# A decoder layer on eight cores: TensorE, ScalarE and VectorE calls ahead of the FFN in another order

**Trace summary.** How to read it: one execution, slowest core, us unless ns; L and a number is a source line. 1 busy time by engine, 2 the same in 40 slices (tenths; PEclk the granted TensorE clock), 3 DMA queues, 4 the chain that set the end, 5 groups by cost and what they waited for, 6 DMA issues and landing times.

```text
span 415.8 us, 6959 instructions; the slowest of 8 cores (413.3 to 415.8 us)
## 1 busy us (share of the span) xinstructions
PE 401.4 (97%) x2688; PEld 355.6 (86%) x2688; DVE 314.8 (76%) x605; ACT 261.8 (63%) x451; POOL 17.4 (4%) x39
## 2 busy tenths in 40 slices
PE   7989999999999999989999999999999999999993
PEld 3868777778986877767999999999999999999992
DVE  2897949999999988789997777777777776555503
ACT  4962869988839689999776444544545446444301
POOL 1020111230000002000000000000000000000000
PEclk9989999999999999999999999999999999999997
DMA  7973754461004333229864655655556547664002
GB/s 204 325 241 104 301 162 124 146 229 41 2 1 135 120 101 98 84 71 315 268 213 145 196 169 197 201 172 184 171 187 189 174 157 199 185 188 127 2 0 102
DMA packets 18864, 64.76 MB, mean 156 GB/s; under 512 B 2492, under 2 KB 2780, under 8 KB 18832
## 3 DMA queue, kind: packets, MB, share of 16 engines
q1 hardware_dynamic: 15840, 55.48, 42.5%
q0 software_dynamic: 2704, 8.66, 6.2%
q10 hardware_dynamic: 288, 0.18, 0.2%
HBM read 63.10 MB, written 1.34 MB: 155 GB/s over the span
## 4 chain that ended last, share of the span: by engine, by line
PE 81%; ACT 10%; DVE 4%; DMA 2%; issue 1%; SPq 0%; DVEq 0%; ACTq 0%
PE bank L612 23%; PE bank L613 23%; PE bank L614 23%; PE bank L650 6%; PE bank L696 4%; DMA head<-in_head 2%; ACT s_p L1090 2%; ACT s_p L1097 2%; PE bank L669 1%; DVE xsq L1361 1%; DVE wx_lo L1341 1%; DVE x_lo L1354 1%; ACT L1090 1%; ACT L1062 1%; ACT qq L1044 1%
## 5 line engine op out<-in xcount | busy, mean ns | idle before, releaser
L999 ACT ACTIVATE w_hi<-w_raw 128x1024 fp32r<-128x1024 f32 (+1 forms) x76 | 78.8, 1037 | 86.5 <-PE bank L614 86.5
L1347 DVE TENSOR_TENSOR w_lo<-w_raw,w_hi 128x1024 fp32r<-128x1024 f32 (+1 forms) x76 | 90.5, 1190 | 14.5 <-ACT w_hi L999 14.5
L612 PE MATMUL bank<-u_hi,w_hi 128*128 128x260 f32 x352 | 99.6, 283 | 0.6 <-DVE u_lo L1852 0.6
L613 PE MATMUL bank<-u_lo,w_hi 128*128 128x260 f32 x352 | 99.4, 282 | 0.0
L614 PE MATMUL bank<-u_hi,w_lo 128*128 128x260 f32 x352 | 99.3, 282 | 0.0
L612 PEld LDWEIGHTS bank<-u_hi,w_hi 128*128 128x128 f32 x352 | 66.2, 188 | 1.0 <-DVE u_lo L1852 1.0
L614 PEld LDWEIGHTS bank<-u_hi,w_lo 128*128 128x128 f32 x352 | 66.3, 188 | 0.0
L613 PEld LDWEIGHTS bank<-u_lo,w_hi 128*128 128x128 f32 x352 | 66.1, 188 | 0.0
L612 PE MATMUL bank<-x_hi,wx_hi 128*128 128x512 f32 (+2 forms) x160 | 61.0, 381 | 1.0 <-DVE wx_lo L1341 1.0
L613 PE MATMUL bank<-x_lo,wx_hi 128*128 128x512 f32 (+2 forms) x160 | 56.4, 353 | 0.0
L614 PE MATMUL bank<-x_hi,wx_lo 128*128 128x512 f32 (+2 forms) x160 | 56.2, 351 | 0.0
(11 more groups left out here) (233 smaller groups left out, 665.5 us busy)
## 6 DMA issues: line engine op xcount, KB each, us to landing
w_raw<-in_units SPq DMA_DIRECT2D x70, 512.0 KB, 4.3
w_raw<-in_units SPq DMA_DIRECT2D x16, 448.0 KB, 3.9
xrow<-in_x_tok POOLq DMA_DIRECT2D x12, 512.0 KB, 4.7
head<-in_head SPq DMA_DIRECT2D x8, 512.0 KB, 11.0
xo<-in_xl SPq DMA_DIRECT2D x4, 516.0 KB, 3.9
raw_a<-in_xh SPq DMA_DIRECT2D x4, 512.0 KB, 10.5
raw_b<-in_xh SPq DMA_DIRECT2D x4, 512.0 KB, 9.3
hT<-in_xl POOLq DMA_DIRECT2D x1, 1040.0 KB, 6.2
```

What stands on the lines that cost most here:

```text
L612: MM(out, wh, xh, start=first, stop=False)
L613: MM(out, wh, xl, start=False, stop=False)
L999: A(dst[:, 0:m], raw(n)[:, 0:m], ACT.Copy).then_inc(whi_ready, 1)
L1347: TT(dst[:, 0:m], raw(n)[:, 0:m], hi[:, 0:m], ALU.subtract).then_inc(w_ready, 1)
```

**Old kernel.**

- median of 3 runs: 419.42 us (419.41 to 419.92)
- the profiled execution, its own time: 417.6 us
- its span on the slowest core (core 5): 415.8 us (413.3 to 415.8 over the cores)
- mean granted TensorE clock, core 5: 0.990
- TensorE matmul busy: 401.4 us (97%)
- VectorE busy: 314.8 us (76%)
- ScalarE busy: 261.8 us (63%)
- shares of the chain that ended last: PE 81%, ACT 10%, DVE 4%, DMA 2%

**Task.**

```python
def _layer(x, mode, ck, cv, conv_prefix, h0, ...):
    u = _rmsnorm(x, g_mix)
    z = u @ w_in + b_in
    q, k, v, xb, yb = jnp.split(z, [512, 640, 768, 1280], axis=-1)
    attn = _attn_prompt(q, k, v, sinks)          # window 128, sinks, ALiBi; with a cache for the sample
    xc, nconv = _causal_conv(xb, conv_prefix, conv_w, conv_b)          # width 4
    r = sigmoid(block_diag(xc, w_a) + b_a); ig = sigmoid(block_diag(xc, w_i) + b_i)
    a = exp(-8 * r * softplus(-lam))
    h_t = a_t * h_(t-1) + sqrt(1 - a_t**2) * (ig * xc)_t               # a scan over 2048 positions
    mix = concat([attn, h * gelu(yb)])
    h = x + mix @ w_out + b_out
    gate, up = split(_rmsnorm(h, g_ffn) @ w_ffn_in)                    # 1024 -> 2 x 2816
    y = h + (silu(gate) * up) @ w_ffn_out                              # then a last RMSNorm
```

**Change tried.** The calls of the three engines stand in another order up to the output projection. The calls themselves, their semaphores, the loads and the tiles are the same. The diff, cut in the middle of ScalarE's and VectorE's part; lines that begin with `---` name the engine:

```diff
  --- TensorE, input projection
   gates(0)
   x_step(1, 3)
   x_step(1, 4)
-  along(1)
   gates(1)
   x_step(1, 5)
+  along(1)
+  gates(2)
   x_step(1, 6)
-  gates(2)
   x_step(1, 7)
   gates(3)
   x_step(2, 0)
   x_step(2, 1)
   gates(4)
   x_step(2, 2)
+  along(3)
+  gates(5)
   x_step(2, 3)
-  gates(5)
   x_step(2, 4)
-  along(3)
+  x_step(2, 5)
   gates(6)
-  x_step(2, 5)
+  along(2)
   x_step(2, 6)
-  along(2)
   x_step(2, 7)
+  gates(7)
   x_step(3, 0)
-  gates(7)
   x_step(3, 1)
   x_step(3, 2)
   x_step(3, 3)
  --- TensorE, from there to the output projection
   x_step(3, 5)
   x_step(3, 6)
   x_step(3, 7)
+  x_step(4, 0)
   gates(8)
-  x_step(4, 0)
   x_step(4, 1)
   x_step(4, 2)
-  gates(9)
   x_step(4, 3)
   x_step(4, 4)
   x_step(4, 5)
+  gates(9)
   x_step(4, 6)
   gates(10)
   x_step(4, 7)
   gates(11)
   in_unit(0)
+  in_unit(1)
   gates(12)
-  in_unit(1)
   in_unit(2)
   gates(13)
   scores(0)
   gates(14)
   in_unit(3)
   gates(15)
+  in_unit(4)
   scores(1)
-  in_unit(4)
   in_unit(5)
+  smp_scores()
   probs_T(0, 0)
-  smp_scores()
   gates(16)
+  in_unit(6)
   probs_T(0, 1)
-  in_unit(6)
   gates(17)
   probs_T(1, 0)
   scores(2)
-  values_T()
   probs_T(1, 1)
   gates(18)
   in_unit(7)
   gates(19)
+  values_T()
   smp_probs_T()
+  smp_attend()
   scores(3)
   attend(0)
-  smp_attend()
   in_unit(8)
   probs_T(2, 0)
   in_unit(9)
+  attend(1)
   probs_T(2, 1)
-  attend(1)
   probs_T(3, 0)
   attend(2)
+  out_unit(0, 0, 2)
   probs_T(3, 1)
-  out_unit(0, 0, 2)
   out_unit(1, 0, 2)
+  out_unit(2, 0, 2)
   attend(3)
-  out_unit(2, 0, 2)
   out_unit(3, 0, 2)
   out_unit(0, 2, 4)
   out_unit(2, 2, 4)
  --- ScalarE, start
   x_tile(0)
   split_wx(0)
+  split_wx(1)
+  x_tile(1)
   x_square(0)
-  x_tile(1)
-  split_wx(1)
+  x_tile(2)
   x_square(1)
-  lam_exp()
-  x_tile(2)
   split_wx(2)
   x_square(2)
   x_tile(3)
+  x_square(3)
   split_wx(3)
-  x_square(3)
+  split_wx(4)
   x_tile(4)
-  split_wx(4)
+  split_wx(5)
   x_tile(5)
-  split_wx(5)
   x_square(4)
+  x_square(5)
+  x_square(6)
   x_tile(6)
   split_wx(6)
-  x_square(5)
+  x_square(7)
+  split_wx(7)
+  lam_exp()
   x_tile(7)
-  split_wx(7)
-  x_square(6)
-  x_square(7)
   x_tile(8)
   x_tile(9)
   x_tile(10)
   x_tile(11)
+  stds(0)
   x_tile(12)
-  stds(0)
-  x_tile(13)
   rows(0)
   keep_along(0)
-  x_tile(14)
+  x_tile(13)
   rows(1)
...
  --- ScalarE, gates of block 1 and what follows
   rows(12)
   stds(3)
+  x_tile(24)
   x_tile(25)
+  keep_along(2)
   x_tile(26)
+  decay(6)
   x_tile(27)
-  keep_along(2)
-  decay(6)
   x_tile(28)
+  decay(7)
   x_tile(29)
-  decay(7)
   x_tile(30)
+  root(1)
   x_tile(31)
-  root(1)
   z_copy(3)
   decay(8)
   decay(9)
...
  --- ScalarE, attention
   decay(11)
   root(2)
   in_read_unit(0)
+  in_read_unit(1)
   decay(12)
-  in_read_unit(1)
   in_read_unit(2)
   decay(13)
   decay(14)
+  exps(0)
   in_read_unit(3)
-  exps(0)
   decay(15)
+  norms(0)
+  in_read_unit(4)
   root(3)
-  in_read_unit(4)
-  norms(0)
   exps(1)
   probs_T(0)
+  decay(16)
   in_read_unit(5)
-  decay(16)
   norms(1)
   probs_Tb(0)
   in_read_unit(6)
   probs_Tb(1)
   decay(18)
   exps(2)
+  decay(19)
   in_read_unit(7)
-  decay(19)
-  gelu_square(1)
   root(4)
   smp_hi()
+  attn_hi(0)
+  gelu_square(1)
   norms(2)
   exps(3)
-  attn_hi(0)
   gelu(0)
+  split(10)
   probs_T(2)
-  split(10)
   norms(3)
+  attn_hi(1)
   probs_Tb(2)
-  attn_hi(1)
+  split(11)
   gelu(1)
-  split(11)
+  lru_hi(0)
   probs_T(3)
   split(12)
+  in_read_unit(8)
   attn_hi(2)
+  gelu_square(2)
   probs_Tb(3)
-  lru_hi(0)
   split(13)
-  in_read_unit(8)
-  gelu_square(2)
+  lru_hi(1)
   in_read_unit(9)
+  gelu(2)
+  gelu_square(3)
   attn_hi(3)
-  gelu_square(3)
-  gelu(2)
-  lru_hi(1)
   gelu(3)
   split(14)
   lru_hi(2)
  --- VectorE, start
   dve.wait_ge(vec_in, 16)
+  setup_1b()
+  setup_1()
   x_tile(0)
   split_wx(0)
-  setup_1()
+  split_wx(1)
   x_tile(1)
-  split_wx(1)
   x_tile(2)
   split_wx(2)
   x_tile(3)
   split_wx(3)
-  setup_1b()
+  add_squares(0, 2, 2, 4)
+  split_wx(4)
   x_tile(4)
-  split_wx(4)
   x_tile(5)
+  x_tile(6)
   split_wx(5)
-  add_squares(0, 2, 2, 4)
-  x_tile(6)
-  split_wx(6)
-  x_tile(7)
-  split_wx(7)
   add_squares(4, 6, 2, 8)
   add_squares(0, 4, 2, 8)
   add_last_squares()
+  split_wx(6)
+  split_wx(7)
+  x_tile(7)
   x_tile(8)
-  x_tile(9)
   rstds(0)
   setup_2()
   z_block(0)
+  x_tile(9)
   tap(0)
+  taps(0, 1)
+  tap(1)
   x_tile(10)
-  taps(0, 1)
+  taps(1, 1)
+  taps(0, 2)
+  taps(1, 2)
+  taps(0, 3)
   x_tile(11)
-  taps(0, 2)
   x_tile(12)
-  taps(0, 3)
-  tap(1)
   x_tile(13)
-  taps(1, 1)
+  rstds(1)
+  tap(2)
...
  --- VectorE, attention
   tap(12)
   tap(13)
   taps(12, 1)
-  taps(12, 2)
   taps(13, 1)
   gated(10)
-  taps(12, 3)
   taps(13, 2)
+  taps(12, 2)
+  z_own()
   tap(14)
   gated(11)
-  tap(15)
   taps(14, 1)
   taps(14, 2)
+  tap(15)
+  taps(12, 3)
   taps(13, 3)
-  z_own()
   taps(15, 1)
+  taps(15, 2)
   taps(14, 3)
-  taps(15, 2)
   taps(15, 3)
   scan(2)
   softmax_1(0)
   gated(12)
   gated(13)
+  recips(0)
   tap(16)
   taps(16, 1)
   gated(14)
-  recips(0)
   softmax_1(1)
   taps(16, 2)
   gated(15)
   tap(17)
+  smp_query()
   taps(16, 3)
   tap(18)
+  taps(17, 1)
+  taps(18, 1)
   tap(19)
-  taps(17, 1)
+  taps(19, 1)
   taps(17, 2)
-  taps(18, 1)
-  taps(19, 1)
-  smp_query()
-  taps(17, 3)
   taps(18, 2)
   taps(19, 2)
+  taps(17, 3)
   smp_max()
   recips(1)
-  taps(18, 3)
   scan(3)
   gated(16)
+  taps(18, 3)
   softmax_1(2)
   gelu_in_half(0)
   taps(19, 3)
   smp_norm()
+  gated(17)
   values()
   smp_probs()
-  recips(2)
-  gated(17)
```

More of the change, by code:

```diff
@@ L1172, in _ @@
             x_tile(11)
+            stds(0)
             x_tile(12)
-            stds(0)
-            x_tile(13)
             rows(0)
             keep_along(0)
-            x_tile(14)
+            x_tile(13)
             rows(1)
-            x_tile(15)
-            x_tile(16)
-            x_tile(17)
             rows(2)
             rows(3)
+            x_tile(14)
+            x_tile(15)
             stds(1)
+            x_tile(16)
             decay(0)
+            x_tile(17)
             x_tile(18)
             rows(4)
+            x_tile(19)
+            x_tile(20)
+            rows(5)
             decay(1)
-            x_tile(19)
-            rows(5)
-            x_tile(20)
             x_tile(21)
+            decay(2)
             keep_along(1)
-            decay(2)
             rows(6)
+            rows(7)
+            rows(8)
             decay(3)
-            rows(7)
             root(0)
-            rows(8)
             stds(2)
+            rows(9)
             decay(4)
-            rows(9)
+            x_tile(22)
             rows(10)
-            x_tile(22)
+            keep_along(3)
+            rows(11)
             decay(5)
-            keep_along(3)
             x_tile(23)
-            rows(11)
-            x_tile(24)
             rows(12)
             stds(3)
+            x_tile(24)
             x_tile(25)
+            keep_along(2)
             x_tile(26)
+            decay(6)
             x_tile(27)
-            keep_along(2)
-            decay(6)
             x_tile(28)
+            decay(7)
             x_tile(29)
-            decay(7)
             x_tile(30)
+            root(1)
             x_tile(31)
-            root(1)
             z_copy(3)
@@ L1661, in _ @@
             z_block(0)
+            x_tile(9)
             tap(0)
+            taps(0, 1)
+            tap(1)
             x_tile(10)
-            taps(0, 1)
+            taps(1, 1)
+            taps(0, 2)
+            taps(1, 2)
+            taps(0, 3)
             x_tile(11)
-            taps(0, 2)
             x_tile(12)
-            taps(0, 3)
-            tap(1)
             x_tile(13)
-            taps(1, 1)
+            rstds(1)
+            tap(2)
             x_tile(14)
-            taps(1, 2)
+            gated(0)
             x_tile(15)
+            tap(3)
             taps(1, 3)
             x_tile(16)
-            tap(2)
+            taps(3, 1)
             taps(2, 1)
-            rstds(1)
-            tap(3)
             taps(2, 2)
-            gated(0)
             taps(2, 3)
-            taps(3, 1)
             x_tile(17)
-            taps(3, 2)
-            gated(1)
-            taps(3, 3)
             x_tile(18)
@@ L1691, in _ @@
             x_tile(20)
+            taps(3, 2)
+            taps(3, 3)
+            gated(1)
             x_tile(21)
+            gated(2)
             z_block(1)
-            gated(2)
             tap(4)
             tap(5)
+            tap(6)
             taps(4, 1)
@@ L1699, in _ @@
             taps(4, 2)
+            gated(3)
+            taps(4, 3)
             taps(5, 2)
-            tap(6)
-            taps(4, 3)
-            gated(3)
+            tap(7)
             taps(6, 1)
-            tap(7)
             taps(5, 3)
+            taps(7, 1)
             taps(6, 2)
-            taps(7, 1)
+            rstds(2)
             taps(6, 3)
-            rstds(2)
             scan(0)
+            x_norm(0)
```

(48 more changed lines are left out.)

**Predicted.** TensorE was taken to bound the kernel to about 147 us, ScalarE to about 189 us, then TensorE again. Gains of 0.75 + 0.5, about 1.2 us of 419.4, gave 418.2 us, between 416.2 and 420.4 us.

**After the run.** Change in run time: +1.1%.

| | before | after |
|---|---|---|
| median | 419.42 us | 423.9 us (423.08 to 425.22, 4 runs) |
| ratio to before, 95% interval | | 1.0108 (1.0081 to 1.0136) |
| profiled execution: its own time, span of core 5 | 417.6, 415.8 us | 424.0, 422.2 us |
| spans of the 8 cores | 413.3 to 415.8 us | 416.1 to 422.2 us |
| TensorE busy, core 5 | 401.4 us (97%) | 402.4 us (95%) |

The change made the kernel slower by 4.5 us. The work is the same; the share of TensorE's time in which it works has fallen. The page's slices after, counted from 0, to be laid beside those of before: slice 1 of PE is 8 (was 9), and slice 18 is 7 (was 9).

The account below looks back on a forecast made before the run.

Parts of the forecast that it names:

- Only idle time and slow-clock time ahead of 190 us can change: Whole kernel: no work is added or removed, so only idle and slow-clock time before 190 us can change.
- The start: VectorE's setup ahead of the first input tile: 2.1 us lost, 3.6 us gained, net 1.5 us, half of it taken.
- the wait for the squares: TensorE's 1.62 idle us before the square sums should go, with the half-speed clock after it, worth about 1.7 us.
- The clock's fall: At the start, near 8 us: the longer wait may lower TensorE's clock by itself; a reason for halving the gain.
- Waits at `along(2)` and `gates(7)`, one place earlier: Near 90 us: these waits, now one place earlier, might stop TensorE by 1 us more; part of the slower end.
- Gaps at the end of attention filled by `out_unit` parts: Among the probability transposes: out_unit parts fill TensorE's gaps, bringing back perhaps 0.5 of 2.1 idle us.
- The way to a slower end: TensorE's clock falls after the longer start wait, and waits near 90 us stop it 1 us more: about 420.3 us.

**Why the prediction was wrong.**

The main cause of the measured outcome: the new order opens waits of TensorE that the old one did not have, most of all in the stretch of the three input blocks with their gates. The kernel before with the new order in that stretch alone took 421.78 us beside 418.52 us, ratio 1.0079 (1.0053 to 1.0105), of the change's 1.0108. Two things make the waits there. On the cores where the load of a token row lands late, ScalarE stands for it (6.55 us on the slowest core of the changed kernel), and TensorE behind it at the next gates. And on every core TensorE waited 1.0 to 1.5 us at the second gates of the second block (`gates(5)`), which the order had moved up by one input step, while ScalarE now squares a token row (1.04 us) ahead of the call that these gates need. Moving ScalarE's squares is enough for a loss of that size: with only the token-row squares `rows(1)`, `rows(2)`, `rows(3)`, `rows(7)`, `rows(8)` and `rows(9)` moved ahead of input tiles and of the gates' activations, the kernel before took 423.03 us beside 417.44, ratio 1.0103 (1.0065 to 1.0140). It is not the only way to it: putting ScalarE's order of that stretch back in the changed kernel shortened the stretch from 83.4 to 82.4 us on the median core, but left the time (ratio 1.0104), since the slowest core was then one with a late start and a late weight. How the 4.5 us divide among start, middle and last part stays open; alone they cost 0.9, 3.3 and 1.5 us.

Point by point:

- **"Only idle time and slow-clock time ahead of 190 us can change": right in kind, but the prediction priced only the gaps that were there.** TensorE's work stayed (401.4 and 402.4 us busy, the latter with more time at half clock), its idle time grew, in part behind 190 us: the slowest core waited 1.3 us at 197.75 us and 0.4 us at 200.13 us for the low parts of weights. The step that failed is the term for new waits in the stretch that TensorE bounds, ahead of 147 us. The sum put it at nothing, with 1 us of risk near 90 us, and added nothing for gaps that the order could open. Before, the stretch from the first gates of the first block to the last gates of the third (`gates(0)` to `gates(11)`) had no TensorE wait at all and took 81.2 us on all cores; after, 82.5 to 84.8 us. That no wait is listed said nothing of how near each was: at `gates(5)` there were 1.4 us to spare.
- **The start, a loss of 2.1 us against 3.6 us gained, net 1.5, halved to 0.75 us faster: the size was off, and its sign.** The first product was expected at 10.8 us and came at 12.2 us on the slowest core, 9.3 us on the fastest. The mechanism was right: the wait for the squares went. But the vectors were taken to land at 6.3 us, one core's figure in a trace in which they came at 4.9 to 7.2 us by core; on core 5 they came at 7.6 us after the change. VectorE's setup alone, moved ahead of the first tile, made the kernel 0.9 us of 418.5 slower (ratio 1.0022, 1.0003 to 1.0040), since the slowest core then waited up to 4.9 us and ran at half clock. The clock's fall had been named only as a risk.
- **Waits at `along(2)` and `gates(7)`, one place earlier, given as 1 us of risk near 90 us: the wrong calls.** The waits came at `gates(1)` (0.8 us on core 5, up to 1.7 us) near 54 us and at `gates(5)` (1.0 to 1.5 us on every core) near 81 us. One at `along(2)`, 0.4 to 1.0 us, came only when ScalarE's order of that stretch was put back.
- **Gaps at the end of attention filled by `out_unit` parts, 0.5 us gained: wrong.** The parts moved up needed weights whose low parts were not ready. With the new order only behind `gates(11)`, the kernel took 420.04 us beside 418.52 (ratio 1.0035, 1.0012 to 1.0058), a loss of 1.5 us; TensorE waited there 1.0 to 1.7 us by core for those low parts, and 0.6 us at `gates(18)` and 0.8 us for the sample's values besides.
- **The way to a slower end, the clock's fall at the start and 1 us near 90 us, 420.3 us in all:** the right kind of loss, but too few places; the measured 423.9 us lies 3.5 us above the upper end of the range, 420.4.

That the clock falls by half after a wait is seen at 14 to 16 us in the changed kernel (granted 0.50, its lower level of 1.2 GHz, after 4.0 us without work). The Trainium skill, "TensorE: Matmul & The Clock Gate", section "What's actually happening", says that the throttled state is the default and that activity releases it. The trace agrees: TensorE multiplied again from 12.20 us on, and the granted clock was 0.93 from 16 to 18 us and 1.00 from 18 to 20 us. Not each such wait lost the clock, though: one of 2.5 us at the same place on another core did not.

**What to carry to other kernels.**

Before calls are reordered on in-order engines, ask of each call moved up what it waits for at its latest, on the slowest core, and which calls then stand behind it. A list of waits does not show this slack; it is the time from the end of what a call needs to the start of the call, read from two rows, and a call put in between uses it up even when its own load is there. A call that waits for a load (here the square of a token row) should not stand ahead of one that another engine needs soon. An order fits its partners: ScalarE's new order with the old ones of the others cost 2.4%, with the new ones of the middle 0.8%, and the kernel's time is that of the core on which the waits add up.

**What the runs showed of the hardware.**

- The same load lands at other times on other cores of one execution: that of the fourth token row at 39.5 us on core 3 and 43.5 us on core 2, in the trace of the kernel with the new middle alone, though it was issued at 33.0 and 34.0 us. From 40 to 46 us, while it was on its way in the changed kernel, the DMA share of core 5 was 0.90 to 1.07:

```profile
40.00:42.00 2.00, 2.00 (x11) 1.61 (x10) 1.97 (x5) 0.00 (x0) 0.34 (x1) 1.00 1.07 193
42.00:44.00 2.00, 2.00 (x10) 1.64 (x9) 2.00 (x5) 0.00 (x0) 0.00 (x0) 1.00 0.90 264
44.00:46.00 2.00, 2.00 (x10) 1.61 (x10) 2.00 (x5) 0.00 (x0) 0.00 (x0) 1.00 1.05 391
```

  The input blocks (issued by SyncE) and the token rows (issued by GpSimd) share that time. The Trainium skill, "DMA: Bandwidth & Descriptors", section "Issuing engines are not separate DMA queues", says that loads started by different engines run on the same 16 DMA engines and interleave; the rows agree, though no run here varied the issuing engine.
- The same wait can lose the clock on one core and not on another. With ScalarE's new order of the middle alone, TensorE waited 3.03 us for the same activation on cores 0 and 1; core 0 stayed at granted clock 1.00, core 1 fell to 0.55 to 0.60 over the next two windows of 2 us. A wait of 2.0 us was followed by 0.50 on core 2 with the new middle alone, while one of 2.5 us on core 1 at the start of the changed kernel was followed by 1.00.
- The small load of the vectors, 49 KB, took 5.6 us to land before and 6.8 us after on core 5, beside loads of 512 KB. Over the cores of the kernel before it was there at 4.9 to 7.2 us.
